# Two-layer-pair transformer kernel: the few-token expert product split by contraction block instead of by output tile

## What was changed

The few tokens' up product and what follows it are put differently.

- Before, array half j takes output tile j: for each of the 8 contraction blocks, two matmuls of 256 columns (gate and up of tile j). ScalarE takes silu of the gate part (128x128), VectorE multiplies it by the up part, TensorE transposes the 128x128 result, ScalarE copies it from PSUM into `few_hid`.
- After, array half k mod 2 takes contraction block k: one matmul of 512 columns for each block, so that PSUM holds two partial sums, one in each half of the partitions. ScalarE copies all 128x512 into `few_up`; TensorE then multiplies each of its four 128x128 blocks (as weights) by `both_halves` (128x64, two identities one above the other), which adds the two partial sums and turns them in one; ScalarE takes silu of the 128x128 gate part and VectorE multiplies it by the up part into `few_hid`.
- The up slots in DRAM hold [w1 | w3] instead of [w1 tile 0 | w3 tile 0 | w1 tile 1 | w3 tile 1], and the many tokens' silu and multiply read contiguous halves of PSUM.
- `both_halves` is made once, in the router.

```diff
@@ -327,8 +327,7 @@
         few_tokens = [pflat[:, 4096 + a * 512:4608 + a * 512].rearrange("p (k m) -> p k m", k=KD) for a in range(2)]
         many_out = pflat[:, 5120:6144]
         h_flat = hT[:, :, :].rearrange("p k t -> p (k t)")
-        few_out, pair_back = h_flat[:, 0:1024], h_flat[:, 1536:2048]
-        few_gated = [h_flat[:, 1024 + a * P:1024 + a * P + P] for a in range(2)]
+        few_out, few_up, pair_back = h_flat[:, 0:1024], h_flat[:, 1024:1536], h_flat[:, 1536:2048]
         pair_taken = [0]
 
         def pair_take(n):
...
@@ -341,6 +340,7 @@
         few_back = pair_take(NT * P).rearrange("p (t m) -> p t m", t=NT)
         few_hid = [pair_take(2 * FEW) for _ in range(2)]
         few_silu = [pair_take(2 * FEW) for _ in range(2)]
+        both_halves = pair_take(FEW)
         column_twice = pair_take(P)
         expert_of, expert_key, expert_rank, order_f, room, excess = (pair_take(8) for _ in range(6))
         place_of = pair_take(64).rearrange("p (a b) -> p a b", a=8)
...
@@ -646,14 +646,6 @@
                 step(i, 1, None)
             step(EXPERT_CHUNKS // 2 - 1, 0, EXPERT_CHUNKS - 2)
             step(EXPERT_CHUNKS // 2 - 1, 1, EXPERT_CHUNKS - 1)
-
-        def gate_part(columns, w):
-
-            return columns.rearrange("p (j w n) -> p j w n", j=2, w=2)[:, :, w, :]
-
-        def by_tile(columns):
-
-            return columns.rearrange("p (j n) -> p j n", j=2)
 
         def pair_used(s, what, half=0):
 
...
@@ -1066,22 +1058,22 @@
                        .then_inc(many_down_high, 1)
 
                 def silu_of_few(s):
-                    act.wait_ge(*pair_used(s, "few", 1))
+                    act.wait_ge(few_turned, s + 1)
                     if s >= 2:
-                        act.wait_ge(few_gated_here, s - 1)
-                    act.activation(few_silu[s % 2], bank(5, 0, P), ACT.Silu).then_inc(few_silu_here, 1)
+                        act.wait_ge(few_hid_here, s - 1)
+                    act.activation(few_silu[s % 2], bank(6, T, T + P), ACT.Silu).then_inc(few_silu_here, 1)
 
                 def silu_of_many(s):
                     act.wait_ge(*pair_used(s, "many", 1))
                     if s >= 2:
                         act.wait_ge(many_hid, s - 1)
-                    act.activation(by_tile(ff_silu[:, s % 2, :]), gate_part(bank(4), 0), ACT.Silu).then_inc(many_silu, 1)
-
-                def hid_of_few(s):
-                    act.wait_ge(few_turned, s + 1)
-                    if s >= 2:
-                        act.wait_ge(*pair_used(s - 2, "few_down"))
-                    act.activation(few_hid[s % 2], bank(6, T, T + P), ACT.Copy).then_inc(few_hid_here, 1)
+                    act.activation(ff_silu[:, s % 2, :], bank(4, 0, T), ACT.Silu).then_inc(many_silu, 1)
+
+                def few_up_of(s):
+                    act.wait_ge(*pair_used(s, "few", 1))
+                    if s:
+                        act.wait_ge(few_turned, s)
+                    act.activation(few_up, bank(5), ACT.Copy).then_inc(few_up_here, 1)
 
                 def hid_high_of(s):
                     act.wait_ge(many_turned, s + 1)
...
@@ -1123,17 +1115,17 @@
                     up_high_of(0, half)
                 for s in range(PAIR_STEPS):
                     if s:
-                        hid_of_few(s - 1)
+                        silu_of_few(s - 1)
                         evacuate_side(s - 1)
                         down_high_of(s - 1)
                     silu_of_many(s)
                     if s + 1 < PAIR_STEPS:
                         up_high_of(s + 1, 0)
-                    silu_of_few(s)
+                    few_up_of(s)
                     hid_high_of(s)
                     if s + 1 < PAIR_STEPS:
                         up_high_of(s + 1, 1)
-                hid_of_few(PAIR_STEPS - 1)
+                silu_of_few(PAIR_STEPS - 1)
                 down_high_of(PAIR_STEPS - 1)
                 outs(PAIRS - 1)
 
...
@@ -1984,16 +1976,16 @@
                         pe.wait_ge(*pair_here(s, "few", half))
                         w = pair_ring(s, "few", half).rearrange("p (k n) -> p k n", k=4)
                         for k in range(4):
-                            d = 4 * half + k
-                            for j in range(2):
-                                last = mm(bank(5, 0, T)[tile(j), :], few_tokens[p % 2][:, d, :], w[:, k, j * T:j * T + T],
-                                          d == 0, d == KD - 1)
+                            last = mm(bank(5)[tile(k % 2), :], few_tokens[p % 2][:, 4 * half + k, :], w[:, k, :],
+                                      half == 0 and k < 2, half == 1 and k >= 2)
                         last.then_inc(weights_used, 1)
 
                 def few_turn(s):
-                    pe.wait_ge(few_gated_here, s + 1)
+                    pe.wait_ge(few_up_here, s + 1)
                     pe.wait_ge(many_hid_low, s + 1)
-                    pe.transpose(bank(6, T, T + P), few_gated[s % 2], const("ident")).then_inc(few_turned, 1)
+                    for m in range(4):
+                        last = mm(bank(6, T + m * FEW, T + m * FEW + FEW), few_up[:, m * P:m * P + P], both_halves)
+                    last.then_inc(few_turned, 1)
 
                 def few_down(s):
                     p, c = divmod(s, EXPERT_CHUNKS)
...
@@ -2630,6 +2622,8 @@
                 ts(rank, rank, 2.0, None, ALU.is_lt, ALU.bypass).then_inc(*moe_vec.step("sel"))
                 dve.wait_ge(*moe_vec.at("sel", 0))
                 dve.tensor_reduce(expert_of, lower, AX, ALU.add).then_inc(*moe_vec.step("expert"))
+                ident = const("ident")
+                tt(both_halves, ident[:, 0:FEW], ident[:, FEW:P], ALU.add).then_inc(*moe_vec.step("halves"))
                 dve.wait_ge(*moe_vec.at("expert", 0))
                 dve.wait_ge(*moe_pe.at("spots", 0))
                 stt(expert_key, bank(5, 16, 24), 8.0, expert_of, ALU.mult, ALU.subtract).then_inc(*moe_vec.step("key"))
...
@@ -2732,18 +2726,17 @@
                     dve.wait_ge(many_down_high, s + 1)
                     tt(pair_ring(s, "many_down", 0, True), pair_ring(s, "many_down"), f32(down_high[s % 2]), ALU.subtract).then_inc(many_down_low, 1)
 
-                def gated_of_few(s):
+                def hidden_of_few(s):
                     dve.wait_ge(few_silu_here, s + 1)
                     if s >= 2:
-                        dve.wait_ge(few_turned, s - 1)
-                    tt(few_gated[s % 2], bank(5, P, T), few_silu[s % 2], ALU.mult).then_inc(few_gated_here, 1)
+                        dve.wait_ge(*pair_used(s - 2, "few_down"))
+                    tt(few_hid[s % 2], bank(6, T + P, 2 * T), few_silu[s % 2], ALU.mult).then_inc(few_hid_here, 1)
 
                 def hidden_of_many(s):
                     dve.wait_ge(many_silu, s + 1)
                     if s >= 2:
                         dve.wait_ge(many_turned, s - 1)
-                    tt(by_tile(ff_mid[:, s % 2, :]), gate_part(bank(4), 1), by_tile(ff_silu[:, s % 2, :]), ALU.mult)\
-                        .then_inc(many_hid, 1)
+                    tt(ff_mid[:, s % 2, :], bank(4, T, 2 * T), ff_silu[:, s % 2, :], ALU.mult).then_inc(many_hid, 1)
 
                 def hidden_low(s):
                     dve.wait_ge(many_hid_high, s + 1)
...
@@ -2775,12 +2768,12 @@
                 for s in range(PAIR_STEPS):
                     p, c = divmod(s, EXPERT_CHUNKS)
                     if s:
+                        hidden_of_few(s - 1)
                         side(s - 1)
                         down_low_of(s - 1)
                     hidden_of_many(s)
                     if s + 1 < PAIR_STEPS:
                         up_low_of(s + 1, 0)
-                    gated_of_few(s)
                     hidden_low(s)
                     if s + 1 < PAIR_STEPS:
                         up_low_of(s + 1, 1)
...
@@ -2788,6 +2781,7 @@
                         if p + 1 < PAIRS:
                             picks(p + 1)
                         back_picks(p)
+                hidden_of_few(PAIR_STEPS - 1)
                 down_low_of(PAIR_STEPS - 1)
                 for q in range(4):
                     add(PAIRS - 1, q, 4 + q)
...
@@ -3260,7 +3253,7 @@
             w1, w3, w2 = column_slots(w1), column_slots(w3), row_slots(w2)
             for i in range(len(w1)):
                 if kind == "first1":
-                    both = np.stack([w.reshape(P, KD, 2, P) for w in (w1[i], w3[i])], 3)
+                    both = np.concatenate([w.reshape(P, KD, COLS) for w in (w1[i], w3[i])], 2)
                     stream[at + 3 * c:at + 3 * c + 2] = both.reshape(P, 2, SLOT).transpose(1, 0, 2)
                     stream[at + 3 * c + 2] = w2[i]
                     c += 1
```

(9 more changed lines are left out.)

## The program it belongs to

```python
def moe_swiglu(x, w_router, w1, w3, w2):
    ...
    logits = (t @ w_router).astype(jnp.float32)
    top_val, top_idx = lax.top_k(logits, TOP_K)
    top_w = jax.nn.softmax(top_val, axis=-1)
    combine = jnp.sum(jax.nn.one_hot(top_idx, N_EXPERTS, dtype=jnp.float32) * top_w[..., None], axis=1)
    out = jnp.zeros_like(t)
    for e in range(N_EXPERTS):
        # swiglu: (silu(t @ w1) * (t @ w3)) @ w2
        out = out + combine[:, e:e + 1].astype(t.dtype) * swiglu(t, w1[e], w3[e], w2[e])
    return out.reshape(bn, s, d)
```

## Where the time went without the edit

| | us |
|---|---|
| median of 3 runs | 2375.06 (2372.73 to 2379.52) |
| the profiled execution's own time | 2372.73 |
| span of its trace | 2370.9 |
| TensorE busy | 2290.5 (97%) |
| VectorE busy | 1482.0 (63%) |
| ScalarE busy | 958.5 (40%) |
| DMA queue 1 (the weight stream) | 589.34 MB, 62.7% of 16 engines' span |

### One profiled run, no edit

How to read it: one execution, slowest core, us unless ns; L and a number is a source line. 1 busy time by engine, 2 the same in 40 slices (tenths; PEclk the granted TensorE clock), 3 DMA queues, 4 the chain that set the end, 5 groups by cost and what they waited for, 6 DMA issues and landing times.

```text
span 2370.9 us, 37111 instructions
## 1 busy us (share of the span) xinstructions
PE 2290.5 (97%) x14988; PEld 1924.3 (81%) x14988; DVE 1482.0 (63%) x1842; ACT 958.5 (40%) x1149; POOL 44.8 (2%) x37
## 2 busy tenths in 40 slices
PE   5999999999999999999999998989999999998999
PEld 4889998878667666767766666888999899987998
DVE  5844885964455555555555554663799787853564
ACT  3214433212444444444444442223433556643342
POOL 0100000100000000000000000020000000000000
PEclk9989999989999999999999999999999999999999
DMA  9845895853999999999999994312688343432552
GB/s 380 326 168 190 332 361 194 324 228 161 395 421 412 422 421 414 396 421 410 414 404 421 410 421 159 140 36 102 240 358 342 137 159 144 143 107 107 181 192 89
DMA packets 90431, 656.85 MB, mean 277 GB/s; under 512 B 10032, under 2 KB 10288, under 8 KB 10800
## 3 DMA queue, kind: packets, MB, share of 16 engines
q1 hardware_dynamic: 80928, 589.34, 62.7%
q10 hardware_dynamic: 9360, 65.52, 6.8%
HBM read 653.76 MB, written 1.05 MB: 276 GB/s over the span
## 4 chain that ended last, share of the span: by engine, by line
PE 88%; DVE 6%; DMA 2%; issue 2%; ACT 2%; ACTq 0%; DVEq 0%; SPq 0%
PE bank L1413 86%; DVE work L2295 2%; DMA ring<-stream_dram 1%; DVE ring_rounded L2283 1%; PE bank L1957 1%; DMA work<-stream_dram 1%; DVE rstd L2343 1%; DVE ff_mid L2289 0%; DVE xT L2289 0%; DVE ring L2295 0%; PE bank L1793 0%; PE bank L1996 0%; DVE yT L2289 0%; DVE ff_mid L2286 0%; ACT hT L925 0%
## 5 line engine op out<-in xcount | busy, mean ns | idle before, releaser
L2283 DVE TENSOR_TENSOR ring_rounded<-ring,work_rounded 128x2048 fp32r<-128x2048 f32 x223 | 512.6, 2300 | 287.2 <-ACT work_rounded L1065 179.2
L1413 PE MATMUL bank<-work_rounded,proj_rounded 128*128 128x512 f32 x1000 | 309.6, 408 | 2.5 <-DVE ring_rounded L2283 2.5
L1413 PE MATMUL bank<-h_heads_rounded,work_rounded 128*128 128x256 f32 x1344 | 278.9, 280 | 0.0
L1413 PE MATMUL bank<-yT_rounded,ring_rounded 128*128 128x256 f32 x960 | 273.2, 285 | 0.0
L1413 PE MATMUL bank<-hT,ring 128*128 128x256 f32 x1088 | 243.8, 384 | 2.0 <-ACT hT L946 2.0
L1413 PEld LDWEIGHTS bank<-hT,ring 128*128 128x128 f32 x1088 | 208.1, 192 | 37.9 <-issue 9.8
L1413 PEld LDWEIGHTS bank<-work_rounded,proj_rounded 128*128 128x128 f32 x1000 | 190.4, 191 | 48.1 <-issue 2.9
L1413 PEld LDWEIGHTS bank<-h_heads_rounded,work_rounded 128*128 128x128 f32 x1344 | 220.5, 189 | 3.0 <-issue 2.9
L1413 PEld LDWEIGHTS bank<-yT_rounded,ring_rounded 128*128 128x128 f32 x960 | 186.0, 194 | 0.0
L1058 ACT ACTIVATE work_rounded<-ring 128x2048 fp32r<-128x2048 f32 x86 | 164.4, 1911 | 13.2 <-DMA ring<-stream_dram 13.2
L1413 PE MATMUL bank<-work_rounded,ff_hid_rounded 128*128 128x512 f32 x508 | 160.3, 408 | 2.2 <-DVE work_rounded L2283 2.2
(11 more groups left out here) (332 smaller groups left out, 4258.0 us busy)
## 6 DMA issues: line engine op xcount, KB each, us to landing
ring<-stream_dram SPq DMA_DIRECT2D x477, 1024.0 KB, 7.8
work<-stream_dram SPq DMA_DIRECT2D x84, 1024.0 KB, 9.3
work<-stream_dram ACTq DMA_DIRECT2D x56, 1024.0 KB, 9.3
params<-params_dram ACTq DMA_DIRECT2D x1, 1728.5 KB, 28.8
consts<-consts_dram ACTq DMA_DIRECT2D x1, 1568.0 KB, 37.5
cond<-cond_dram ACTq DMA_DIRECT2D x2, 512.0 KB, 3.8
xT<-x_dram ACTq DMA_DIRECT2D x1, 1024.0 KB, 10.2
out_dram<-xT SPq DMA_DIRECT2D x1, 1024.0 KB, 3.9
```

The lines of the kernel that those rows point to most:

```text
L1413: return pe.matmul(o, lhsT=a, rhs=b, start=start, stop=stop, skip_group_check=True)
L2283: return dve.tensor_tensor(o, a, b, op)
```

## Measured

Run time went up by 1.7%.

| | before | after |
|---|---|---|
| median, us | 2374.65 (2372.73 to 2379.52, 4 runs) | 2414.19 (2413.66 to 2416.96, 4 runs) |
| span of the trace, us | 2370.9 | 2414.4 |
| TensorE busy, us | 2290.5 | 2338.5 |

The ratio is 1.0166, 95% interval [1.0148, 1.0183]: 39.5 us slower. Nearly all the added time lies between the first and the last turn of the many tokens' hidden values. Here are the rows of that turn, first of the kernel before (L1957), then of the changed one (L1949): durations min/median/max in ns, then first and last start in us.

What follows compares the result with a forecast made beforehand. TensorE was taken to pace the 56 expert steps: 0.2 us (up product) + 0.8 us (turn) = 1.0 us a step, 56 us in all, less about 4 us given back, so 2375 + 52 = 2427 us, between 2412 and 2438.

Steps and rivals of the forecast that it cites:

- What bounds the stage: Paired expert stage, 56 steps: TensorE sets the pace, so a step's gain or loss on TensorE counts 56 times.
- The rival theory: Expert steps: weight transfers already pace them, TensorE's added work fills hidden waits, time stays at 2376 us; chance of same 0.03.
- The turn: Few tokens' turn on TensorE: one transpose of 0.11 us becomes eight instructions of 0.11 us each, 0.8 us extra a step.
- The up product: Few tokens' up product on TensorE: 3.63 us becomes 3.84, 0.2 us more a step, the one at the end twice as long.
- ScalarE and VectorE: Larger ScalarE copy, later silu and small multiply in each step: hidden under the next many-token up product, adding nothing.
- The slack given back: Expert stage: slower steps leave the weight transfers a little more room, which may give back about 4 us in all.

## Looking back

### Why the prediction of 2427 us was right in cause and direction, and 13 us too high

The kernel took 2414.19 us, 39.5 us more than before, because the few tokens' turn became eight instructions in place of one: it holds TensorE for 0.81 to 0.84 us a step instead of 0.11, in 56 steps. The prediction named this cause, but expected 52 us in all; the measured time is only 2 us above the lower end of its range (2412 to 2438).

**What bounds the stage: held.** The prediction said that TensorE sets the pace of the 56 expert steps, although the DMA engines showed a share of 1.00. In the changed kernel TensorE is still busy for 50.00 of 50 us, and the steps are longer by what TensorE got in addition. The rival theory, that transfers already paced the steps and would swallow the added work, is refuted: with only the turn made dearer the kernel took 2417.09 us, against 2376.78 before.

**The turn: this is the cause, and its size was read well.** The few tokens' turn was one transpose, one instruction of 0.11 us. It became four f32 matmuls, one for each 128x128 block of the operand, and each of them is two instructions: eight instructions of 128x128 weights and 64 moving columns. The prediction priced them at 0.11 us each from the gathering of tokens, which has the same form, and got 0.8 us extra a step. In the trace they stand 0.112 us apart and hold TensorE for 0.84 us (0.81 in some steps), and a step without side work grew by 0.75 us, from 14.26 to 15.01. Times 56 that is 42 us, close to the measured 39.5; the prediction had 45 for it. Two runs show it from both sides: with the new up product and ScalarE's new order kept, but a single transpose in the turn (three of the four blocks not turned), the kernel took 2374.77 us, ratio to before 0.9993 [0.9983, 1.0002]; with everything of before kept and only the turn made of eight such instructions, 2417.09 us, ratio 1.0165, where the whole change has 1.0166.

**What the eight instructions pay for.** With the turn of the kernel before made of eight instructions, and 128 moving columns in place of 64, they took 0.88 us instead of 0.83, the 55 steps 876.2 us instead of 876.6, and the kernel 2420.75 us instead of 2417.09 (their intervals overlap). So doubling the columns cost next to nothing. That alone would also fit a fixed price for each instruction. Three other stretches of the kernel before, all at full granted clock, speak for the weight load (after the tiles: size of the weights, then of what moves):

```profile
114.01 1.71 PE L1413 MATMUL bank<-work 128*64 128x32 f32 x27
...
127.27 1.09 PE L1413 MATMUL bank<-h_heads,proj 128*64 128x128 f32 x8
...
565.51 0.96 PE L1413 MATMUL bank<-work,consts 128*128 128x8 f32 x8
```

By their single starts, instructions with 128 weight columns stand 0.112 us apart even with 8 moving columns, and with 64 weight columns and 32 moving ones 0.058 us, half of it. With 64 weight columns and 128 moving ones it is 0.109 us again: there the moving columns set the distance. So 128 moving columns cost about as much as a load of 128 weight columns, and the wide turn stood just where the two are level; 256 moving columns stand 0.216 us apart. The Trainium skill, "TensorE: Matmul & The Clock Gate", section "LDWEIGHTS (loading the stationary operand)", puts a load at its number of weight columns divided by 1.2, in ns, which makes 107 ns for 128 columns; by that rule, the trace's 0.112 us from one instruction to the next agrees within 5%. The record of a single load is longer, 0.19 us, and overlaps the next one.

**The up product: this step failed.** The prediction added 0.2 us a step, 11 us in all. It took the two halves of the array to run staggered, with one instruction left alone at the end, which would be twice as long at 512 columns as at 256. In the traces the product took 3.55 us before, to the start of the next matmul, and takes 3.53 us after: 32 instructions of 256 columns start in pairs every 0.216 us, 16 of 512 columns in pairs every 0.429 us, the two of a pair 7 ns apart, and none is alone. The run with the new up product and the single transpose, 2374.77 us against 2376.78 before, had room for no such 11 us. This term is 11 of the 13 us of error. What went wrong is a reading: the prediction took 3.63 us, which runs from 1111.22 to 1114.85, the modelled end of the last instruction (the merged row of the last sixteen starts at 1112.95 and is 1.90 us long), though the next matmul starts at 1114.78. The same timeline shows that the first sixteen instructions lasted from 1111.22 to 1112.95, 1.73 us, which is eight periods of 0.216 us with none left over. The single starts show all of it: 16 pairs in 3.45 us and 0.1 us more until the next matmul starts, where the prediction counted 17 periods. The Trainium skill, "TensorE: Matmul & The Clock Gate", section "Measured speedup vs the span model" under Part 3, says that matmuls on separate tiles start about 4 ns apart. The 7 ns of this trace are of that order, but they seem to lie between the two instructions of one matmul (see the last part), so it stays open whether this is the same thing.

**ScalarE and VectorE: held.** A copy of 128x512 (0.60 us) stands where a silu of 128x128 (0.28 us) stood, and silu and multiply moved behind the turn. They were called hidden, and the run that kept them with a single transpose showed no loss (2374.77 us against 2376.78), though in its trace the 55 steps took 2.6 us more than before.

**The slack given back: right in kind, too large.** The prediction expected that longer steps leave the transfers room and give back some 4 us, without a source for the size. All steps but the first and the last two grew by 0.62 to 0.78 us; the last two grew by only 0.33 and 0.16 us, so about 1 us came back. (The first grew by 1.10 us. There, in both kernels, TensorE waits some 4 us for VectorE, and its granted clock stands for a while at the lower of its two levels, 1.2 GHz; the new turn took 1.70 us there.) At the last steps the chain of before passed through a transfer:

```profile
1414.19 12.13 DMA ring<-stream_dram
```

After the change, at the same place it stays on TensorE:

```profile
1457.79 0.37 PE bank L1949 x2
1458.16 14.68 PE bank L1405 x68
```

The waits of ScalarE for the weight slots tell the same, in us in total, times and the longest; first the kernel before, then the changed one:

```profile
ACT work_rounded L1065 <- DMA ring<-stream_dram: 137.2, 36, 6.6
```

```profile
ACT work_rounded L1057 <- DMA ring<-stream_dram: 80.8, 34, 3.9
```

Longer steps give the transfers room, but TensorE had hardly waited for them, except at the very end. The stage as a whole, before and after (length, then busy time of TensorE, its weight loads, VectorE, ScalarE and GpSimd; granted clock, DMA share, GB/s), shows how little there was to give back:

```profile
596.00:1431.00 835.00, 830.21 (x4638) 578.63 (x4638) 451.93 (x389) 390.27 (x411) 0.00 (x0) 1.00 1.00 413
```

```profile
597.60:1472.90 875.30, 871.64 (x4143) 561.15 (x4144) 453.55 (x388) 400.76 (x411) 0.00 (x0) 1.00 0.98 394
```

TensorE was idle for 4.8 us before and for 3.7 us after, so 1.1 us came back and more than 4.8 us never could have.

**The sum as measured.** 0.75 us a step times 56 is 42 us, less about 1 us at the end: 41 us, beside 39.5 us between the medians. Between the spans of the two profiled executions lie 43.5 us: 40.2 us in the stage, 1.6 us ahead of it and 1.7 us behind it; the runs of the kernel before differ by more than that among themselves (2372.73 to 2379.52 us). Of the prediction's 13 us too many, the up product makes 11 and the turn 3 (45 for 42), and 3 go the other way, as only 1 us of slack came back where 4 were expected; the remaining 2 us are within the spread of the runs.

### What to carry to other kernels

Price an f32 matmul with few moving columns by its instructions and their weight loads, not by its columns: each instruction with 128 weight columns took 0.112 us here, with 8, 64 or 128 moving columns alike, and four products of 64 columns, two instructions each, in place of one transpose cost 0.75 us a step. A sum folded into a turn is no free ride when the operand to be turned becomes four times as wide. Where a term of the forecast hangs on how instructions overlap at the ends of a group, read their single start times first, or at least measure from the start of one group to the start of the next: the end of a merged row is modelled and can lie behind the next start (here 1114.85 for 1114.78).

### What was unexpected in the hardware

- Instructions with 64 weight columns and 512 moving ones start in pairs, 7 ns apart, and take 0.43 us for the pair; most likely a pair is the two instructions of one f32 matmul. With 128 weight columns each instruction of 256 moving columns takes 0.216 us by itself, one after the other. Sending consecutive matmuls to the same half of the array instead of alternate halves changed the up product from 3.53 to 3.58 us only; the starts within a pair were then 58 ns apart, from the second pair on. A product all on one half was not tried.
- Waits of the weight loads labelled "issue" (time in which the engine waited for nothing that the profile shows) rose from 84.3 us to 183.1 us between 600 and 1520 us. With the new up product and a single transpose they were 178.5 us at the time of the kernel before, so they cost nothing. A likely reason, not tested: there are half as many loads for the up product, and each stands behind a matmul twice as long.
